# Moving 16 modulation units per layer from the SSM's input stage to its output stage

**Trace summary.** How to read it: one execution, slowest core, us unless ns; L and a number is a source line. 1 busy time by engine, 2 the same in 40 slices (tenths; PEclk the granted TensorE clock), 3 DMA queues, 4 the chain that set the end, 5 groups by cost and what they waited for, 6 DMA issues and landing times.

```text
span 2405.4 us, 29478 instructions
## 1 busy us (share of the span) xinstructions
PE 2100.5 (87%) x10959; PEld 1694.9 (70%) x10959; DVE 1608.4 (67%) x1791; ACT 1164.1 (48%) x1155; POOL 339.5 (14%) x385
## 2 busy tenths in 40 slices
PE   4979966687999999689757679999999999999995
PEld 1757845575788888557646568888888888888884
DVE  2474275264445554655753479898989898989897
ACT  3223242234322222333413247777777777777775
POOL 2024941110200000023951110000000000000000
PEclk9979977798999999789968879999999999999998
DMA  8556301442722232257214559999999999999994
GB/s 271 193 198 223 118 5 19 123 150 95 238 96 98 95 105 88 88 181 256 73 17 133 184 186 395 379 383 371 384 364 390 371 385 363 389 370 384 366 384 149
DMA packets 248711, 544.76 MB, mean 226 GB/s; under 512 B 13896, under 2 KB 62880, under 8 KB 248480
## 3 DMA queue, kind: packets, MB, share of 16 engines
q1 hardware_dynamic: 226848, 485.59, 56.5%
q0 software_dynamic: 10224, 34.36, 5.0%
q10 hardware_dynamic: 11552, 23.64, 2.6%
HBM read 519.38 MB, written 27.30 MB: 227 GB/s over the span
## 4 chain that ended last, share of the span: by engine, by line
PE 44%; DVE 5%; POOL 4%; ACT 2%; DMA 2%; issue 2%; SPq 0%; ACTq 0%; POOLq 0%; DVEq 0%
PE bank L463 39%; POOL ssm_state L2206 1%; PE bank L920 1%; POOL scan_tmp L2201 1%; DVE split L1463 1%; POOL scan_tmp L2204 1%; POOL scan_tmp L2202 1%; ACT split L1036 1%; PE bank L495 1%; PE bank L725 1%; DMA raw<-in_w_mod 1%; DMA chunk_mats<-lag_blocks 0%; DMA sig_b<-gate_scratch 0%; ACT L1388 0%; SPq L2339 0%
## 5 line engine op out<-in xcount | busy, mean ns | idle before, releaser
L1463 DVE TENSOR_TENSOR split<-raw,split 128x2048 fp32r<-128x2048 f32 x221 | 512.4, 2328 | 306.8 <-ACT split L1036 304.5
L463 PE MATMUL bank<-split,block_in 128*128 128x512 f32 x2688 | 637.8, 393 | 4.5 <-DVE block_in L1468 2.3
L463 PEld LDWEIGHTS bank<-split,block_in 128*128 128x128 f32 x2688 | 498.1, 188 | 114.7 <-DVE split L1463 10.1
L1036 ACT ACTIVATE split<-raw 128x2048 fp32r<-128x2048 f32 x221 | 422.4, 1915 | 206.7 <-PE bank L463 198.9
L463 PE MATMUL bank<-HT,split 128*128 128x512 f32 (+1 forms) x1824 | 379.5, 370 | 2.9 <-DVE HT L1468 2.9
L463 PEld LDWEIGHTS bank<-HT,split 128*128 128x128 f32 x1824 | 319.7, 191 | 60.1 <-DVE HT L1468 3.3
L463 PE MATMUL bank<-split,block_hidden 128*128 128x512 f32 x1344 | 314.9, 390 | 0.0
L463 PEld LDWEIGHTS bank<-split,block_hidden 128*128 128x128 f32 x1344 | 251.3, 188 | 52.6 <-DVE split L1463 0.2
L463 PE MATMUL bank<-split,HT 128*128 128x512 f32 (+1 forms) x816 | 178.4, 381 | 29.3 <-DVE HT L1468 24.4
L463 PEld LDWEIGHTS bank<-split,HT 128*128 128x128 f32 x816 | 146.9, 200 | 62.9 <-DVE HT L1468 25.4
L2294 POOL DMA_INDIRECT token_out<-block_out_rows,dest x4 | 4.9, 1224 | 948.5 <-ACTq L1427 947.6
(11 more groups left out here) (345 smaller groups left out, 2313.2 us busy)
## 6 DMA issues: line engine op xcount, KB each, us to landing
raw<-in_w_exp_up SPq DMA_DIRECT2D x56, 1024.0 KB, 7.5
raw<-in_w_mod SPq DMA_DIRECT2D x48, 1024.0 KB, 7.2
raw<-in_w_exp_down SPq DMA_DIRECT2D x48, 1024.0 KB, 6.8
raw<-in_w_exp_gate SPq DMA_DIRECT2D x40, 1024.0 KB, 7.2
raw<-in_w_in SPq DMA_DIRECT2D x26, 1024.0 KB, 5.1
exp_small<-in_w_exp_gate SPq DMA_DIRECT2D x24, 1024.0 KB, 7.0
exp_tok<-in_w_exp_gate SPq DMA_DIRECT2D x24, 1024.0 KB, 7.1
exp_x<-in_w_exp_up SPq DMA_DIRECT2D x24, 1024.0 KB, 7.0
```

The lines of the kernel that those rows point to most:

```text
L463: ins = nc.tensor.matmul(outp, lhs(x, w), rhs(x, w), start=start and j == 0, stop=stop and j == 2)
L1036: nc.scalar.activation(split[:, slot, 0, :], src, ACT.Copy).then_inc(w_round, 1)
L1463: V_.tensor_tensor(split[:, slot, 1, :], src, split[:, slot, 0, :].bitcast(F), ALU.subtract).then_inc(w_split, 1)
```

**Old kernel.**

| what | value |
|---|---|
| time, median of 3 runs | 2406.17 us (2405.96 to 2412.74) |
| the profiled execution, its own time | 2407.22 us |
| span of the profile | 2405.4 us |
| TensorE busy | 2100.5 us (87%) |
| VectorE busy | 1608.4 us (67%) |
| ScalarE busy | 1164.1 us (48%) |
| GpSimd busy | 339.5 us (14%) |
| SSM input stage, layer 1 (1059 to 1117 us) | 58.0 us: TensorE 48.94, VectorE 35.86, DMA share 0.83, 289 GB/s |
| gates, attention and scan, layer 1 (1117 to 1224 us) | 107.0 us: TensorE 78.93, GpSimd 100.38 |
| SSM output stage, layer 1 (1225 to 1295 us) | 70.0 us: TensorE 51.52, VectorE 36.66, DMA share 0.29, 50 GB/s |
| glu, merge and output projection, layer 1 (1295 to 1353 us) | 58.0 us: TensorE 33.27 |

**Task.**

```python
for l in range(DEPTH):
    mod_l = jnp.split((cond_lat @ w_mod[l] + b_mod[l])[:, None, :], 6, axis=-1)
    h_l = _modulate(_rmsnorm(x, norm_g[l, 0]), mod_l[0], mod_l[1])
    q_l, k_l, v_l, u_l, ga_l, gb_l = _split_proj(h_l @ w_in[l])
    ...
    o_l = _latent_window_attention(q_lh, k_lh, _heads(v_l, N_KV_HEADS), k_c, v_c, attn_sink[l])
    y_l, y_c = _bidir_ssm(u_l, u_c, a_bar, b_bar, c_mat, ssm_d[l], not last)
    s_l = _glu(y_l, w_glu[l], b_glu[l])
    m_l = _merge(o_l, s_l, ga_l, gb_l, w_branch_attn[l], w_branch_ssm[l], w_out[l])
    x = x + mod_l[2] * _rmsnorm(m_l, norm_g[l, 1])
    ...

def _glu(y, w, b):
    g = jax.nn.gelu(y)
    return g * jax.nn.sigmoid(g @ w + b)

def _merge(o_attn, y_ssm, g_attn, g_ssm, w_pa, w_pb, w_o):
    m = jax.nn.sigmoid(g_attn) * (o_attn @ w_pa) + jax.nn.sigmoid(g_ssm) * (y_ssm @ w_pb)
    return m @ w_o
```

**Change tried.** The 16 modulation units of each layer, their sums, their copies on ScalarE and their columns on VectorE leave the loop of the input stage and stand in the loop of the output stage. Their loads come behind those of the first unit of the attention branch (`pa`, 0) and of the glu, and SyncE issues them step by step between the small transfers of the output stage. TensorE takes the first branch product ahead of the glu. y is stored and loaded in two halves, the first while the second is computed. The glu uses banks 4 to 7, the turned gate columns bank 5. Each root of the norms behind the output projection and the feed-forward part is taken right behind its square.

```diff
-MOD_SUM = (0, 1, 4, 5, 2, 3, 2, 3, 2, 3, 2, 3)
+MOD_SUM = (0, 1, 4, 5, 4, 5, 4, 5, 4, 5, 4, 5)
...
         for i in range(8):
-            if i == 2:
-                mods(16 * (l + 1), 16 * (l + 2))
             rows(("gate", l, i), w, 0, 8, 1280 + 256 * i, 256)
-        rows(("glu", l), a["w_glu"][l], 0, 4, 0, 512)
         for nb in range(2):
             rows(("pa", l, nb), a["w_branch_attn"][l], 0, 4, nb * 512, 512)
+            if nb == 0:
+                rows(("glu", l), a["w_glu"][l], 0, 4, 0, 512)
+                mods(16 * (l + 1), 16 * (l + 2))
             rows(("pb", l, nb), a["w_branch_ssm"][l], 0, 4, nb * 512, 512)
...
-                m0 = 16 * (l + 1)
                 for q in range(9):
-                    if q >= 2 and q % 2 == 0:
-                        mod_sums(m0 // 4 + q // 2 - 1)
...
-                        for m in range(2 * q, 2 * q + 2):
-                            mod_unit(m0 + m)
...
+                m0 = 16 * (l + 1)
                 for q in range(10):
+                    if q in (2, 4, 6, 8):
+                        mod_sums(m0 // 4 + q // 2 - 1)
+                    if q < 8:
+                        for m in range(2 * q, 2 * q + 2):
+                            mod_unit(m0 + m)
                     if q == 2:
                         pe.wait_ge(rec_done, l + 1)
...
                 attention(l)
                 ssm_out(l)
+                gate_rows(l)
+                first_branch(l)
                 glu(l)
                 merge(l)
...
+                def store_y(s):
+
+                    banks.released(act, ("y", l, 4 * s + 2))
+                    banks.released(act, ("y", l, 4 * s + 3))
+                    act.dma_start(yscr[l, c0:N, s * 256:(s + 1) * 256].rearrange("(c t) h -> c t h", t=T),
+                                  YY[s * 64:s * 64 + (64 if l == 0 else 32), :, :]).then_inc(y_stored[s], 16)
...
                         if nb == 1:
                             banks.released(act, ("out", l, nb, t))
                             square(l, "r0", toks(l), t, YA[:, t, :], JUNK)
-                            if t > toks(l)[0]:
-                                root(l, "r0", toks(l), t - 1)
-                root(l, "r0", toks(l), 3)
+                            root(l, "r0", toks(l), t)
...
             for l in range(L):
-                load_to(RAW[("glu", l)] + 2)
+                m0 = 16 * (l + 1)
+                load_to(RAW[("mod", m0 + 2)])
                 for q in range(8):
                     x = q % 3
                     for side in range(2):
...
                     for t in range(T // 2):
                         sp.dma_start(MI[t * H:(t + 1) * H, x, :, :],
                                      KB[:, x, :, 7 - t:15 - t, :].rearrange("p g t h -> p g (t h)")).then_inc(mi_loaded[x], 16)
+                    load_to(RAW[("mod", m0 + min(2 * q + 4, 15))])
+                load_to(RAW[("pb", l, 0)] + 2)
```

More of the change, by code:

```diff
@@ L415, in build_program @@
         mi_loaded_late = [sem(f"mi_loaded_late{i}") for i in range(3)]
-        y_stored, ld_y, g_hi, g_ready = sem("y_stored"), sem("ld_y"), sem("g_hi"), sem("g_ready")
+        y_stored, ld_y = [sem(f"y_stored{s}") for s in range(2)], [sem(f"ld_y{s}") for s in range(2)]
+        g_hi, g_ready = sem("g_hi"), sem("g_ready")
         s_f, s_hi, s_ready = sem("s_f"), sem("s_hi"), sem("s_ready")
@@ L514, in gate_rows @@
                 pe.wait_ge(gate_cols, 2 * (l + 1))
-                banks.begin(pe, ("grow", l), 2)
-                banks.end(nc.tensor.transpose(bank(2)[0:32, 0:P], GC[:, :, :, :].rearrange("p j s k -> p (j s k)"), EYE),
+                banks.begin(pe, ("grow", l), 5)
+                banks.end(nc.tensor.transpose(bank(5)[0:32, 0:P], GC[:, :, :, :].rearrange("p j s k -> p (j s k)"), EYE),
                           ("grow", l))
@@ L606, in gates @@
                 for i in range(8):
-                    if i == 1:
-                        gate_rows(l)
                     w = unit(("gate", l, i))
@@ L780, in glu @@
                 c0 = 0 if l == 0 else CTX
-                pe.wait_ge(ld_y, 16 * (l + 1))
                 for f in range(4):
+                    pe.wait_ge(ld_y[f // 2], 16 * (l + 1))
                     b = 6 + f % 2
@@ L791, in glu @@
                     key = ("glu", l, f)
-                    banks.begin(pe, key, f)
+                    banks.begin(pe, key, 4 + f)
                     for k in range(4):
-                        ins = mm3(bank(f)[:, c0:N], lambda x, q: w[q][:, k, f * P:(f + 1) * P],
+                        ins = mm3(bank(4 + f)[:, c0:N], lambda x, q: w[q][:, k, f * P:(f + 1) * P],
                                   lambda x, q: GTR[:, x, k, c0:N], k == 0, k == 3)
@@ L799, in glu, with branch, first_branch, merge @@
                         banks.end_unit(ins, key, U[("glu", l)])
-            def merge(l):
+            def branch(l, name, src, nb):
                 c0 = 0 if l == 0 else CTX
+                w = unit((name, l, nb))
+                for f in range(4):
+                    key = (name, l, nb, f)
+                    b = f if name == "pa" else 4 + f
+                    banks.begin(pe, key, b)
+                    for k in range(4):
+                        ins = mm3(bank(b)[:, c0:N], lambda x, q: w[q][:, k, f * P:(f + 1) * P],
+                                  lambda x, q: src[:, x, k, c0:N], k == 0, k == 3)
+                    if f < 3:
+                        banks.end(ins, key)
+                    else:
+                        banks.end_unit(ins, key, U[(name, l, nb)])
+            def first_branch(l):
                 for t in toks(l):
                     banks.released(pe, ("o", l, t))
[L805 to L820, removed]
+                branch(l, "pa", OT, 0)
+            def merge(l):
+                pe.wait_ge(s_ready, 4 * (l + 1))
+                branch(l, "pb", STR, 0)
+                branch(l, "pa", OT, 1)
+                branch(l, "pb", STR, 1)
                 pe.wait_ge(m_ready, 8 * (l + 1))
@@ L1064, in gate_rows @@
                 banks.wait(act, ("grow", l))
-                banks.release(nc.scalar.activation(GROW[:, :], banks_t[2][0:32, 0:P], ACT.Copy), ("grow", l))
+                banks.release(nc.scalar.activation(GROW[:, :], banks_t[5][0:32, 0:P], ACT.Copy), ("grow", l))
                 banks.released(act, ("grow", l))
@@ L1179, in _ @@
                             ACT.Copy).then_inc(v_fwd, 1)
-                    if q % 2 == 1:
-                        mod_copy(4 * (l + 1) + q // 2)
                 for i in range(8):
@@ L1194, in _ @@
                         banks.released(act, ("gate", l, i, f))
-                        if (i, f) == (1, 0):
-                            gate_rows(l)
                         act.dma_start(gscr[l, 2 * i + f, :, c0:N], STG[:, f, c0:N]).then_inc(g_stored[f], 16)
@@ L1244, in _, with load_y @@
                 o_part(3)
+                def store_y(s):
[3 more added lines that the diff above has]
+                                  YY[s * 64:s * 64 + (64 if l == 0 else 32), :, :]).then_inc(y_stored[s], 16)
+                def load_y(s):
+                    act.wait_ge(y_stored[s], 16 * (l + 1))
+                    act.dma_start(YK[:, c0 // P:TT, s * 256:(s + 1) * 256],
+                                  yscr[l, c0:N, s * 256:(s + 1) * 256].rearrange("(t p) n -> p t n", p=P)).then_inc(ld_y[s], 16)
                 for q in range(10):
+                    if q == 9:
+                        load_y(0)
                     if q < 8:
@@ L1260, in _ @@
                                 ins.then_inc(kb_copied, 1)
+                        if q % 2 == 1:
+                            mod_copy(4 * (l + 1) + q // 2)
                     if q >= 2:
@@ L1269, in _ @@
                             banks_t[p % 2][rows, :].rearrange("p (g t h) -> p g t h", g=4, t=T), ACT.Copy), ("y", l, p))
[L1270 to L1277, removed]
+                        if p == 3:
+                            store_y(0)
+                store_y(1)
+                gate_rows(l)
+                load_y(1)
                 for f in range(4):
@@ L1290, in _ @@
                         act.wait_ge(s_f, 4 * l + f - 1)
-                    banks.release(nc.scalar.activation(SGT[:, f % 2, c0:N], banks_t[f][:, c0:N], ACT.Sigmoid,
+                    banks.release(nc.scalar.activation(SGT[:, f % 2, c0:N], banks_t[4 + f][:, c0:N], ACT.Sigmoid,
                                                        bias=CB[:, l, 80 + f:81 + f]), ("glu", l, f))
@@ L1435, in _ @@
                     square(l, "r1", toks(l), t, YA[:, t - 2 * l, :], JUNK)
[L1436 to L1441, removed]
+                    root(l, "r1", toks(l), t)
             for t in toks(1):
@@ L1742, in ssm_in @@
                         v_back(l, q - 2)
-                    if q >= 3 and q % 2 == 1:
-                        mod_columns(4 * (l + 1) + q // 2 - 1)
                 v_back(l, 6)
                 v_back(l, 7)
-                mod_columns(4 * (l + 1) + 3)
```

(3 more changed lines are left out.)

**Outcome.** Change in run time: +5.5%.

The changed kernel takes 2539.51 us (median of 4 runs, 2533.69 to 2541.79) against 2406.07 us for the kernel before in the same comparison: ratio 1.0551, 95% interval 1.0526 to 1.0576. It is slower by some 133 us, where 76 were forecast, and lies outside the stated range.

What follows compares the result with a forecast made beforehand. The prediction took a loop of loads, transfers and TensorE's order to bound the output stage: some 110 us lost, 34 us gained, plus 76 us in sum. It gave 2482 us, 8 times in 10 between 2440 and 2520 us.

Steps and rivals of the forecast that it cites:

- a loop in the output stage: Output stage: unit 2q+1's load waits behind step q-1's transfers, TensorE's lag products wait behind that unit; slower by over 0.3%: 0.86.
- One stretch of this loop: Output stage: lag products 2.3 us, then 2.5 us from their end to VectorE's add that completes the blocks.
- how much each step of the output stage grows: Output stage: seven steps of 7 to 9 us growth, 49 to 63 us per layer, some 110 us in all.
- the sum: Whole kernel: some 110 us lost in the output stages with 34 us gained elsewhere, plus 76 us.
- gains: Both layers: minus 28 us from the input stages and minus 3 us per layer from the early branch, 34 us gained.
- The turn: Output stage: add 2.5, issues 2.0, load 4.5 to 6.8, unit 1.0, read-out near 3, lag products 2.3; 15.3 to 17.6 us.
- The old step: Output stage before the change: 14.25 us for two steps.
- an earlier add on VectorE: Output stage: even if VectorE's add comes a microsecond sooner, each step still grows by 7 us.
- The gain in the input stages: Input stage: without the units VectorE paces 8 steps at about 5.3 us; 58 to about 44 us, minus 28 in all.
- The first branch product ahead of the glu: Before the glu: it covers y's trip to memory and back, leaves the wait for the glu's result bare; minus 3 us per layer.
- the loads might hide: Output stage: loads land in time and hide behind the read-out, only gains stay, 2374 us; faster by over 0.3%: 0.11.

**Why the prediction was wrong.**

**That moving the units would make a loop in the output stage and slow the kernel: right, and this loop is the main cause.** Each of the eight steps of the output stage now holds two of the moved units (1 MB of weights each). SyncE issues the load of a unit only behind the four small transfers of the step before, these wait for that step's lag blocks, and TensorE goes on to the read-out and the lag products only behind the unit. In the changed kernel each output stage grew by about 80 us (63.8 to 146.6 and 62.8 to 142.7) while TensorE waited 134 us in all for loads of these weights (22.7 before). With the loads issued ahead of the small transfers, and nothing else changed, the kernel took 2415.5 us instead of 2539.5. With the units behind the lag products on TensorE and SyncE's order untouched it took 2434.7 us. The Trainium skill (DMA: Bandwidth & Descriptors, section "Issuing engines are not separate DMA queues") holds that starting transfers from several engines saves only the time to issue them, usually small beside the transfer. The rows agree on that time: one issue took 0.60 us beside a load of 5.94, four of them 2.5 us of an 18 us turn. No run here issued these loads from another engine. What the run with the loads ahead of the small transfers shows is a larger cost in the one program, the wait for the lag blocks that stood ahead of the load.

One stretch of this loop was read wrongly and came out right by luck. The prediction went from the read-out through the lag products (2.3 us) and on to VectorE's add that completes the lag blocks (2.5 us), 4.8 us together. The chain of waits ran through VectorE instead: the read-out frees a buffer, VectorE makes the next read matrices in six operations, and its program has the add only behind them, 4.6 us together (1338.56 to 1343.16 us in one turn). In six of the eight steps of layer 1 the add came right behind these operations. The lag products ran beside that.

**The step that failed: how much each step of the output stage grows.** The prediction took 7 to 9 us for each of seven steps per layer, 110 us in all. A step grew by 11.4 us in layer 1, and the output stages of both layers by 162.7 us. That is 53 of the 57 us by which the sum was off; the other 4 are gains, 30.0 us where 34 were forecast (16.1 and 9.2 up to the end of attention in the two layers, 0.8 between the output stages and the output projections, 3.9 elsewhere). In layer 1 of the changed kernel the lag products of the eight steps start at 1288.40 to 1413.32 us, that is 17.8 us per step; in the kernel before at 1237.48 to 1282.30 us, 6.4 per step. These are the rows of the first and last step after, and of the last before (timelines):

```profile
1288.40 3.16 PE L754 MATMUL bank<-read_mats,b_bar 64*16 64x112 f32 x32 [3.01 <-DVE read_mats L1832]
...
1413.32 1.71 PE L754 MATMUL bank<-read_mats,b_bar 64*16 64x112 f32 x32
```

```profile
1282.30 1.71 PE L760 MATMUL bank<-read_mats,b_bar 64*16 64x112 f32 x32
```

Three things were off, all to one side. The turn was put at 15.3 to 17.6 us. In steady state it took 18 to 19: the unit ran 1.94 us, not 1.0; four issues took 2.5 us, not 2.0; the loads took 5.3 to 6.1 us, inside the 4.5 to 6.8 assumed, though nothing shown stood behind the 4.5 (no load of `w_mod` in the kernel before took under 4.99 us). The unit ran at TensorE's lower clock level after its long wait, by a window of the changed kernel (the granted clock is the last number but two, 0.50), where the unit of 1.04 us in the kernel before ran at 1.00:

```profile
1333.55:1335.40 1.85, 1.85 (x9) 0.52 (x10) 0.00 (x0) 0.00 (x0) 0.00 (x0) 0.50 0.95 385
```

The old step was read from two steps in mid-stage (7.1 us), which were slower than the average of 6.4. And the prediction's own terms gave a growth of 8.2 to 10.5 us (15.3 to 17.6 less 7.1); it then took 7 to 9 instead, allowing for an earlier add on VectorE. There was no such slack: the add ended 2.5 us behind the lag products as in the kernel before, since it stands behind the six matrix operations. Against the middle of the forecast, 8 us, these three make about 1.4, 0.7 and 1.3 us of the 3.4 us that were missing per step of layer 1.

**The gain in the input stages, where the units had run, 14 us each: right in kind, too large.** From the first transposes of u to the first scan operation layer 1 went from 65.4 to 54.6 us, a gain of 10.7; in layer 0 the gates start 10.1 us earlier. The prediction took VectorE's 5.3 us per step as the pace. But with the units gone the granted clock fell from 0.85 to 0.53 (windows from the start of the transposes of u to the end of the last state product, the first of the kernel before, the second of the changed one; the second number is the busy time of TensorE):

```profile
1053.61:1116.92 63.31, 52.62 (x386) 33.55 (x386) 40.91 (x67) 17.64 (x32) 4.08 (x5) 0.85 0.77 265
```

```profile
1113.72:1166.31 52.59, 44.69 (x226) 43.23 (x226) 40.13 (x62) 16.63 (x28) 4.07 (x5) 0.53 0.01 2
```

One of the repeats in the changed kernel, from its chain of waits:

```profile
1130.60 0.70 DVE tmp L1745
...
1134.23 0.70 DVE in_mats_pre L1750
...
1134.98 1.97 PE bank L709 x8
1136.95 3.32 PE bank L719 x16
...
1141.92 0.70 DVE tmp L1745
```

Two steps take 11.32 us, and TensorE's transposes and state products stand in that chain with 1.97 and 3.32 us, where they ran for about 1.0 and 2.0 us beside the units. Layer 0 as a whole reached the end of attention 16.1 us earlier, which looks like the 14 us forecast, but 5.9 us of it lie in its gates and attention (171.6 to 165.6 us, granted clock 0.88 and 0.92). With the units back in the input stage those took 166.5 us as well, so that part is not of the move; what it is of stays open.

**The first branch product ahead of the glu, a gain of 3 us per layer: right in kind for layer 0 alone (-4.0 us); in layer 1 the stretch from the last read-out to the output projection lost 3.2 us.** The branch does run while y, the result of the SSM, travels to memory and back, but the trip itself became longer. The loads of the next three weight units now start behind the modulation units, at 1419.0 to 1420.2 us in layer 1, and the last of them landed at 1434.6 us, in the midst of y's trip. The chain of waits after, layer 1:

```profile
1425.44 7.05 DMA y_scratch<-y_chunks
...
1432.51 6.19 DMA y_tok<-y_scratch
```

The two took 3.29 and 3.98 us before. With the units back in the input stage, so that those weights are in place early, they took 5.46 and 2.70 us, and the same stretch lasted 57.5 us, less than the 59.2 before (layer 0: 78.1, less than 85.9). The Trainium skill (DMA: Bandwidth & Descriptors, the same section) says that transfers started by the scalar, sync and gpsimd engines run on the same 16 DMA engines and interleave. That fits this case, where ScalarE issues the trip of y and SyncE the weights; no run here moved these weight loads alone, so this cause is argued and not shown. The other traces go the same way. With the units behind the lag products these loads were started 10 to 13 us ahead of y's last store and had all but landed by then; the chain of waits there:

```profile
1327.21 5.20 DMA y_scratch<-y_chunks
...
1332.44 2.75 DMA y_tok<-y_scratch
```

The stretch lasted 57.2 us. With the loads of the modulation units issued early, the last of the three weight loads landed 9.8 us behind the start of y's last store, the trip took 7.89 and 5.53 us, and the stretch lasted 63.1 us.

**That the loads might hide and the kernel end faster: it did not happen, not even with the order mended.** (The price put on this, 2374 us, is 2 us off its own terms: 2406 less 34 is 2372.) With the loads issued early the kernel took 2415.5 us, but with the units back in the input stage and the other parts of the change kept it took 2393.0 us. Against that last kernel, the one with early loads wins 16.9 and 10.2 us up to the end of attention in the two layers (layer 1 from its transposes of u), loses 19.0 and 18.3 us in the output stages and 4.1 and 5.6 us behind them. In these runs the output stage was a poorer place for the units, beside the order of their loads.

**What to carry to other kernels.**

Before work that needs loads is moved into a stage, write down in what order each engine's program takes its waits there. If the issuing engine, ahead of a load, waits for something that is made only behind the work that uses the load before it, every step pays the whole latency of the load and all that lies ahead of its issue, and free bandwidth doesn't help. When such a ring is priced, follow it through the engines' orders to the last dependency (here a freed buffer, the matrices, then the add), and take the growth it gives as it stands, with the clock that an engine has after waiting. The small matmuls that were taken out of a stage may also have been what held its clock up, so part of the expected gain can go back to slower neighbours.

**What the runs showed of the hardware.**

The granted clock of the input stage of layer 1 was 0.85 with the modulation units beside the transposes and state products, and 0.53 without them, although TensorE was recorded as busy for 46 of 54 us: nearly the whole stage ran at the lower level, 1.2 GHz. With the units put back it was 0.82; what in the mix of work held it up, no run took apart. The Trainium skill (TensorE: Matmul & The Clock Gate, "What's actually happening") says that the throttled state is the default and activity releases it. The trace agrees in that the clock of this stage fell when the units left it and rose when they came back. What I had not expected is that it fell this far in a stage that the records show as mostly busy.
